# Rows of tokens: two engines empty PSUM, inverses by four tiles, eight row buffers, logits with the router stationary

## What was changed

The transposes' banks are emptied by two engines: ScalarE takes the first half of each tile, VectorE the second. ScalarE squares each tile right after its copy and takes the square roots by four tiles. The normed rows have eight buffers instead of two, and the store queue waits once, at the end. The logits are made with the router's 36 columns stationary and 512 tokens moving, for each half of the tokens in a bank of its own; ScalarE copies these to `lt`, and TensorE turns them to tokens, eight tiles in bank 0. The loads of gain and router change places in the queue.

```diff
 
 def stage_to_tokens(nc, K, xt, L):
 
+    HT = N_TILE // 2
     with ExitStack() as ctx:
-        turned, out, squared, inv_r, inv_i, normed, stored, in_, wscaled, logits, added = semaphores(
-            nc, K, "tk_turned", "tk_out", "tk_squared", "tk_rooted", "tk_inverted", "tk_normed", "tk_stored", "tk_in",
-            "tk_w_scaled", "tk_logits", "tk_added")
+        turned, out_a, out_v, squared, inv_r, inv_i, normed, stored, in_, wscaled, logits, copied, logits_turned, added = semaphores(
+            nc, K, "tk_turned", "tk_out_a", "tk_out_v", "tk_squared", "tk_rooted", "tk_inverted", "tk_normed", "tk_stored",
+            "tk_in", "tk_w_scaled", "tk_logits", "tk_copied", "tk_logits_turned", "tk_added")
         gain = ctx.enter_context(nc.sbuf_tensor("tk_gain", [P, D], FP32))
         rw = ctx.enter_context(nc.sbuf_tensor("tk_rw", [P, KD, N_LOGIT], FP32))
         rb = ctx.enter_context(nc.sbuf_tensor("tk_rb", [P, N_LOGIT], FP32))
         junk = ctx.enter_context(nc.sbuf_tensor("tk_junk", [P, D], FP32))
-        h = ctx.enter_context(nc.sbuf_tensor("tk_h", [P, 2, D], FP32))
+        h = ctx.enter_context(nc.sbuf_tensor("tk_h", [P, N_TILE, D], FP32))
+        lt = ctx.enter_context(nc.sbuf_tensor("tk_lt", [N_LOGIT, 2, HALF], FP32))
         ss = ctx.enter_context(nc.sbuf_tensor("tk_ss", [P, 3, N_TILE], FP32))
         with nc.Block(no_gpsimd_drain=True) as block:
 
             @block.sync
             def _(sync):
-                sync.dma_start(gain[:], K.dram["norm_ffn_g_2"].to_broadcast([P, D])).then_inc(in_, 16)
                 sync.dma_start(rw[:, :, 0:N_GROUP], K.dram["router_group_w_2"][0].rearrange("(k p) e -> p k e", p=P)).then_inc(in_, 16)
                 sync.dma_start(rw[:, :, N_GROUP:], K.dram["router_expert_w_2"][0].rearrange("(k p) e -> p k e", p=P)).then_inc(in_, 16)
+                sync.dma_start(gain[:], K.dram["norm_ffn_g_2"].to_broadcast([P, D])).then_inc(in_, 16)
                 sync.dma_start(rb[:, 0:N_GROUP], K.dram["router_group_b_2"].to_broadcast([P, N_GROUP])).then_inc(in_, 16)
                 sync.dma_start(rb[:, N_GROUP:], K.dram["router_expert_b_2"].to_broadcast([P, N_EXPERT])).then_inc(in_, 16)
                 for t in range(N_TILE):
                     sync.wait_ge(normed, t + 1)
-                    sync.dma_start(K.scr["h2"][t * P:(t + 1) * P, :], h[:, t % 2, :]).then_inc(stored, 16)
-                    sync.wait_ge(stored, 16 * (t + 1))
+                    sync.dma_start(K.scr["h2"][t * P:(t + 1) * P, :], h[:, t, :]).then_inc(stored, 16)
+                sync.wait_ge(stored, 16 * N_TILE)
 
             @block.tensor
             def _(pe):
                 for n in range(2 * N_TILE):
                     t, g = n // 2, n % 2
                     if n >= 6:
-                        pe.wait_ge(out, n - 5)
+                        pe.wait_ge(out_v if g else out_a, t - 2)
                     for k in range(4):
                         last = pe.transpose(K.ps[:, n % 6, k * P:(k + 1) * P], K.xT[:, 4 * g + k, t * P:(t + 1) * P], K.ident[:])
                     last.then_inc(turned, 1)
                 pe.wait_ge(wscaled, 1)
+                for g in range(2):
+                    for k in range(KD):
+                        last = pe.matmul(K.ps[0:N_LOGIT, 6 + g, :], rw[:, k, :], K.xT[:, k, g * HALF:(g + 1) * HALF],
+                                         start=(k == 0), stop=(k == KD - 1))
+                    last.then_inc(logits, 1)
+                pe.wait_ge(out_a, N_TILE)
+                pe.wait_ge(out_v, N_TILE)
                 for t in range(N_TILE):
-                    for k in range(KD):
-                        last = pe.matmul(K.ps[:, 7, t * N_LOGIT:(t + 1) * N_LOGIT], K.xT[:, k, t * P:(t + 1) * P], rw[:, k, :],
-                                         start=(k == 0), stop=(k == KD - 1))
-                last.then_inc(logits, 1)
+                    pe.wait_ge(copied, t // HT + 1)
+                    last = pe.transpose(K.ps[:, 0, t * N_LOGIT:(t + 1) * N_LOGIT],
+                                        lt[:, t // HT, t % HT * P:(t % HT + 1) * P], K.ident[0:N_LOGIT, 0:N_LOGIT])
+                last.then_inc(logits_turned, 1)
 
             @block.scalar
             def _(act):
-                for n in range(2 * N_TILE):
-                    t, g = n // 2, n % 2
-                    act.wait_ge(turned, n + 1)
-                    act.activation(xt[:, t, g * HALF:(g + 1) * HALF], K.ps[:, n % 6, :], ACT.Copy).then_inc(out, 1)
                 for t in range(N_TILE):
-                    act.wait_ge(out, 2 * (t + 1))
+                    act.wait_ge(turned, 2 * t + 1)
+                    act.activation(xt[:, t, 0:HALF], K.ps[:, 2 * t % 6, :], ACT.Copy).then_inc(out_a, 1)
+                    act.wait_ge(out_a, t + 1)
+                    act.wait_ge(out_v, t + 1)
                     if t:
                         act.wait_ge(squared, t)
                     act.activation(junk[:], xt[:, t, :], ACT.Square, accum_out=ss[:, 0, t:t + 1]).then_inc(squared, 1)
-                act.wait_ge(squared, N_TILE)
-                act.activation(ss[:, 1, :], ss[:, 0, :], ACT.Sqrt, bias=K.eps_rms[:, 0:1], scale=1.0 / D).then_inc(inv_r, 1)
+                    if t % HT == HT - 1:
+                        part = slice(t + 1 - HT, t + 1)
+                        act.wait_ge(squared, t + 1)
+                        act.activation(ss[:, 1, part], ss[:, 0, part], ACT.Sqrt, bias=K.eps_rms[:, 0:1], scale=1.0 / D
+                                       ).then_inc(inv_r, 1)
+                for g in range(2):
+                    act.wait_ge(logits, g + 1)
+                    act.activation(lt[:, g, :], K.ps[0:N_LOGIT, 6 + g, :], ACT.Copy).then_inc(copied, 1)
 
             @block.vector
             def _(dve):
+                for t in range(N_TILE):
+                    dve.wait_ge(turned, 2 * t + 2)
+                    dve.tensor_copy(xt[:, t, HALF:], K.ps[:, (2 * t + 1) % 6, :]).then_inc(out_v, 1)
                 dve.wait_ge(in_, 16 * 5)
                 for k in range(KD):
                     ins = dve.tensor_scalar(rw[:, k, :], rw[:, k, :], param(K, "norm_ffn_g_2", k), None, ALU.mult)
                 ins.then_inc(wscaled, 1)
-                dve.wait_ge(inv_r, 1)
-                dve.reciprocal(ss[:, 2, :], ss[:, 1, :]).then_inc(inv_i, 1)
-                dve.wait_ge(inv_i, 1)
                 for t in range(N_TILE):
-                    if t >= 2:
-                        dve.wait_ge(stored, 16 * (t - 1))
-                    dve.scalar_tensor_tensor(out=h[:, t % 2, :], in0=xt[:, t, :], scalar=ss[:, 2, t:t + 1], in1=gain[:],
+                    if t % HT == 0:
+                        part = slice(t, t + HT)
+                        dve.wait_ge(inv_r, t // HT + 1)
+                        dve.reciprocal(ss[:, 2, part], ss[:, 1, part]).then_inc(inv_i, 1)
+                        dve.wait_ge(inv_i, t // HT + 1)
+                    dve.wait_ge(out_a, t + 1)
+                    dve.scalar_tensor_tensor(out=h[:, t, :], in0=xt[:, t, :], scalar=ss[:, 2, t:t + 1], in1=gain[:],
                                              op0=ALU.mult, op1=ALU.mult).then_inc(normed, 1)
-                dve.wait_ge(logits, 1)
+                dve.wait_ge(logits_turned, 1)
                 for t in range(N_TILE):
-                    dve.scalar_tensor_tensor(out=L[:, t, :], in0=K.ps[:, 7, t * N_LOGIT:(t + 1) * N_LOGIT],
+                    dve.scalar_tensor_tensor(out=L[:, t, :], in0=K.ps[:, 0, t * N_LOGIT:(t + 1) * N_LOGIT],
                                              scalar=ss[:, 2, t:t + 1], in1=rb[:], op0=ALU.mult, op1=ALU.add).then_inc(added, 1)
                 dve.wait_ge(added, N_TILE)
```

## What the kernel has to compute

```python
h = h + hierarchical_moe(rmsnorm_2(h, norm_ffn_g[l]), ...)

def rmsnorm_2(x, g):
    xf = x.astype(jnp.float32)
    y = xf * lax.rsqrt(jnp.mean(xf * xf, axis=-1, keepdims=True) + EPS) * g.astype(jnp.float32)

def hierarchical_moe(h, rg_w, rg_b, re_w, re_b, w_gate, w_up, w_down):
    xf = h.reshape(T, d)
    g_logits = (xf @ rg_w) + rg_b      # 1024 tokens x 4 groups
    e_logits = (xf @ re_w) + re_b      # 1024 tokens x 32 experts
    ...                                # choose two experts per token, sort tokens by expert
    x_buf = x_ext[row_tok]             # rows of xf gathered for each block of 128
```

## Baseline

| what | before |
|---|---|
| median of 3 runs | 3134.05 us (3133.35 to 3136.05) |
| profiled execution, its own time | 3136.2 us |
| span in its trace | 3134.5 us |
| mean granted TensorE clock | 0.943 |
| TensorE matmuls busy | 2780.1 us, 89% |
| VectorE busy | 1528.3 us, 49% |
| ScalarE busy | 1137.1 us, 36% |
| GpSimd busy | 610.3 us, 19% |

### Its profile

The page is one execution under the profiler, slowest core; times in us unless marked ns, Lnnn a source line. Parts: engine busy times, 40 slices in busy tenths (PEclk is TensorE's granted clock), DMA queues, the critical chain, the costliest instruction groups (busy, mean ns, idle before and its releaser), DMA issues. The chain is left out here.

```text
span 3134.5 us, 39061 instructions
## 1 busy us (share of the span) xinstructions
PE 2780.1 (89%) x15781; PEld 2296.8 (73%) x15781; DVE 1528.3 (49%) x1572; ACT 1137.1 (36%) x1350; POOL 610.3 (19%) x513
## 2 busy tenths in 40 slices
PE   6997979999989995999969988886997299999993
PEld 5885848888868782788767987784876288888882
DVE  5998132222233334100020658884232488989886
ACT  5113031111112224221121534444122277877873
POOL 1000142122200002322011225555220200000102
PEclk9998999999999997999989998998997599999996
DMA  3110093221224421323131333321411499999995
GB/s 110 47 34 27 27 359 103 74 80 60 67 97 149 136 81 38 97 94 100 48 114 61 92 125 96 93 63 70 157 46 63 184 379 414 417 413 414 412 413 227
DMA packets 253533, 476.52 MB, mean 152 GB/s; under 512 B 16273, under 2 KB 178497, under 8 KB 228049
## 3 DMA queue, kind: packets, MB, share of 16 engines
q1 hardware_dynamic: 223296, 365.05, 32.9%
q0 software_dynamic: 21328, 78.48, 6.3%
q10 hardware_dynamic: 8769, 31.10, 2.5%
HBM read 382.99 MB, written 91.59 MB: 151 GB/s over the span
## 5 line engine op out<-in xcount | busy, mean ns | idle before, releaser
L3118 DVE TENSOR_TENSOR ex_w_lo<-xT,ex_w_hi 128x2048 fp32r<-128x2048 f32 x132 | 302.1, 2289 | 61.6 <-ACT ex_w_hi L3058 57.3
L3058 ACT ACTIVATE ex_w_hi<-xT 128x2048 fp32r<-128x2048 f32 x132 | 252.8, 1915 | 102.4 <-PE ps L104 57.8
L102 PE MATMUL ps<-hT_hi,ff_w_hi 128*128 128x512 f32 x704 | 277.2, 394 | 12.5 <-POOL hT_lo L218 12.5
L104 PE MATMUL ps<-hT_hi,ff_w_lo 128*128 128x512 f32 x704 | 275.8, 392 | 0.0
L103 PE MATMUL ps<-hT_lo,ff_w_hi 128*128 128x512 f32 x704 | 275.8, 392 | 0.0
L102 PE MATMUL ps<-ex_w_hi,ex_X_hi 128*128 128x512 f32 x528 | 211.0, 400 | 7.0 <-DVE ex_X_lo L3123 7.0
L104 PE MATMUL ps<-ex_w_hi,ex_X_lo 128*128 128x512 f32 x528 | 207.9, 394 | 0.0
L103 PE MATMUL ps<-ex_w_lo,ex_X_hi 128*128 128x512 f32 x528 | 207.2, 393 | 0.0
L102 PE MATMUL ps<-hT_hi,ga_w_hi 128*128 128x512 f32 x448 | 176.7, 394 | 2.9 <-POOL hT_lo L218 2.9
L103 PE MATMUL ps<-hT_lo,ga_w_hi 128*128 128x512 f32 x448 | 176.0, 393 | 0.0
L104 PE MATMUL ps<-hT_hi,ga_w_lo 128*128 128x512 f32 x448 | 175.7, 392 | 0.0
(11 more groups left out here) (497 smaller groups left out, 6552.9 us busy)
## 6 DMA issues: line engine op xcount, KB each, us to landing
xT<-in_w_up_dram SPq DMA_DIRECT2D x66, 1024.0 KB, 9.0
ex_raw<-in_w_gate_dram SPq DMA_DIRECT2D x64, 1024.0 KB, 8.8
xT<-in_w_down_dram SPq DMA_DIRECT2D x64, 1024.0 KB, 9.4
scr_y<-ff_zero POOLq DMA_DIRECT2D x1, 24576.0 KB, 76.8
dn_w<-in_w_down_dram SPq DMA_DIRECT2D x44, 512.0 KB, 3.5
scr_y<-ex_yo POOLq DMA_DIRECT2D x33, 512.0 KB, 8.4
ga_w<-in_w_in_dram SPq DMA_DIRECT2D x28, 512.0 KB, 4.0
ff_w<-in_w_gate_dram SPq DMA_DIRECT2D x22, 512.0 KB, 3.9
```

Source lines behind the costliest of these rows:

```text
L102: pe.matmul(out, w_hi, x_hi, start=start, stop=False)
L104: return pe.matmul(out, w_lo, x_hi, start=False, stop=stop)
L3058: act.activation(w.hi[:, n % PART, :], raw[n % RAW], ACT.Copy).then_inc(rounded, 1)
L3118: dve.tensor_tensor(w.lo[:, n % PART, :], raw[n % RAW], w.hi[:, n % PART, :], ALU.subtract).then_inc(split, 1)
```

## On the chip

About level: a run takes 0.34% less time than it did.

The kernel took 3134.05 us before (median of 7 runs) and 3123.64 us after (7 runs): 10.4 us less. The ratio is 0.9966, 95% interval 0.9954 to 0.9978.

A forecast was written before the change was run, and what follows sets the result against it. The logits were to end the stage: first product near 2395, about 16 us of products until 2411, then 3 us, next stage at about 2414 against 2423.55. That is 9.5 us less: 3124.5 us, range 3120.5 to 3131.

The forecast's parts named there:

- The chain that was forecast: In the row-making stage, the logits, no longer the normed rows, end the stage; next stage at about 2414 against 2423.55.
- The logits take over the end: At the stage's end: last store lands near 2408, logits' products run until 2411 and end the stage.
- The products' length: On TensorE: 16 wide logit products take about 16 us, with some 4 us at half clock; a like group took 13.9 us.
- The strongest way to the other side: Clock stays at 0.50 through all 16 logit products: they take 27.5 us, stage ends near 2426, kernel needs 3136 us.
- ScalarE was forecast to be done: Per tile one copy (about 0.6 us) and one square (about 1.25 us, 10 us over eight), done near 2399.5.
- the freeing of a bank by the fifth copy: ScalarE paces the transposes; its fifth copy frees a bank near 2392.
- the logits' start: After last transposes, VectorE's last copy and the router scaling, the first logit product comes near 2395.
- The tail of copy, turns, VectorE and barrier: After the products: last ScalarE copy, four transposes, eight small VectorE operations and the barrier add 3 us.
- four rows were to be made before ScalarE was done: VectorE normalizes four tiles before ScalarE ends near 2399.5 and four after, until about 2405.
- the expert stage shifts whole: The stage's 9.5 us saving moves the following expert stage earlier as a whole.

## Review

### Why the prediction was right

Forecast were 3124.5 us, within 3120.5 to 3131 us; measured were 3123.64 us. The chain that was forecast is the one that the runs show, and that is why the time fell in the range. That it fell within 0.9 us is in part luck: the stage itself came out 1.5 us shorter than forecast, and two sets of runs of the kernel before had medians 2.1 us apart (3134.05 and 3136.18 us).

**The main cause.** The stage that turns the residual into rows of tokens fell from 41.55 us to 30.55 us, because its rows no longer wait for their stores and the logits beside them became short enough to let it end sooner. Before, its end was set by the normed rows: each store waited for the one ahead, so that they were issued 2.6 us apart, and VectorE waited 8.1 us for one of its two buffers to come free. Eight buffers and no wait between stores, with everything else as before, made the stage 33.57 us and the kernel 0.9972 of its time (0.9962 to 0.9982); the whole change gave 0.9966 (0.9954 to 0.9978). The other 3 us come from the rest together: with wide logits added the stage took 32.05 us, and with the divided emptying and inverses 30.55 us. These shares hold for that order of steps. With the two buffers and the waits kept and everything else changed, the stage took 34.49 us in one execution, since the rows start 6.9 us earlier; the buffers are worth 3.9 us then. Which of the two waits, the queue's or VectorE's, cost the time was not separated by a run; the stores' spacing, equal to their time to landing, points at the queue's.

**The logits take over the end.** This was forecast and holds: after the change VectorE waits 6.7 us for TensorE at the end, and no row waits for a store. How much hangs on it was more than the forecast told. With the narrow logits put back under the rest of the change the stage took 41.47 us and the kernel 0.9997 (0.9987 to 1.0006). The logits can start only 12.0 us into the stage instead of 7.75 us. The transposes end 2.8 us later, as they wait for copies of ScalarE, which squares each tile in between; the other 1.4 us go to VectorE's last copy and its scaling of the router's weights behind it.

**The products' length.** Forecast 16 us, with about 4 us at the lower clock level; measured 15.50 us. Without the pacing of the transposes the same products stayed at a granted clock of 1.00 and took 13.92 us, so the lower level cost 1.6 us, where the forecast had allowed about 2 us. The page "TensorE: Matmul & The Clock Gate" of the Trainium skill says in its Part 1, in "What's actually happening", that "the default state is throttled, and activity releases the throttle". The wide products agree: the clock stood at 0.50 from 2391 and was at 1.00 from 2395. With the narrow products put back the trace differs: their records filled 27.5 us and the clock stayed at 0.50 to the end.

**The strongest way to the other side** was that the clock stays low through all products, 27.5 us. It did not happen to the wide products. With the narrow ones put back it did: there the clock was at 0.50 through all of them, and they took 27.5 us, the same figure by chance, since these are other products. The forecast likened this to the narrow products before, of which it holds only in part: they ran at 1.00 for their first 4.2 us and at 0.50 for the other 19.5 us.

**Terms that were mis-sized.** ScalarE was forecast to be done 17.5 us into the stage, and was at 15.4 us. The forecast's own terms, 0.6 us for a copy and 1.25 us for a square of each of eight tiles from 0.66 us on, add up to 15.5 us; the other 2 us had no term behind them. A tile took 1.67 us: the square took 1.06 us of it, as the next copy does not wait until the square's sum is read out, where before each square did and they came 1.24 us apart. The waits that made up for this are the first square's for VectorE's half (0.6 us) and the two square roots (0.3 us each). The same surplus put the freeing of a bank by the fifth copy at 10 us, where it came at 8.9 us, and the logits' start at 13 us, where it came at 12.0 us. Together with the products this makes the stage 30.55 us instead of 32 us; the errors go the same way and are small. The tail of copy, turns, VectorE and barrier was put at 3 us and took 3.1 us. One step off the last chain missed: four rows were to be made before ScalarE was done, but they ran from 12.0 to 16.9 us, as VectorE had its copies and the scaling first; the last store still landed 2.9 us before the products ended.

**Nothing is given back.** Forecast was that the expert stage shifts whole; from the stage's end to the kernel's end the trace has 710.95 us before and 710.94 us after.

### What to carry to other kernels

Where two chains meet at a barrier, work out the end of each: taking 8 us off the last one pays until the other is last, and a part that adds little to it can be what keeps the gain: the wide logits took 1.5 us off the stage once the store waits were gone, and without them the rest of the change left it at 41.47 us. Look at what a new order does to the engine that it does not touch: dividing the copies and squaring early started the rows 6.9 us sooner and the logits 4.2 us later. Judge a change of some us in one stage by the length of that stage in the trace, since the stages ahead of it scattered by 8.5 us over six traces here.

### What the runs showed of the hardware

Narrow fp32 products (128 columns stationary, 36 moving) ran at about 0.1 us a record at a granted clock of 1.00 (20 records in the 2 us from 2392, in the kernel before) and 0.215 us at 0.50 (with the narrow logits put back). In the kernel before the clock fell to 0.50 under them at 2394 and stayed there for their last 19.5 us. With them put back it had fallen just ahead of them, after transposes with gaps and an idle stretch, and did not come back in their 27.5 us, although no gap stood between their records. The same logits with 36 columns stationary and 512 moving took 13.9 us in 32 records at 1.00; after the change they began at 0.50, and the clock rose to 1.00 some 3 us later, while they ran.

Eight stores of 512 KB on one queue without waits kept their time to landing near 2.8 us with eight buffers as the only change, as against 2.6 us when each waited for the one ahead. With the narrow logits put back under the whole change it was 3.7 us (2.6 to 4.2 us). While they ran without waits the DMA engines moved 417 GB/s (2396 to 2399.5 us, after the change); with a wait for each, 208 GB/s (2406 to 2414 us, before). So waiting for each store had left about half of that bandwidth unused.
